# Two smaller transfers at two places of the experts' ring, and merged load semaphores, in a hybrid-layer kernel

## The chip, the cores and the metric

The kernel is one program on one core of one Trainium2 chip. The metric is the device time of one execution in microseconds (us), as the median over several runs. The time before is 1412.0 us, the median of 3 runs (1411.06, 1412.0 and 1415.34).

## The reference, cut to what matters

One token sequence of 256 rows by 1024 columns in float32 goes through a hybrid layer and then through two conv/pool layers. The first block computes a norm, an input projection, two attention branches, gates and an output projection; then the routed experts; then a gated projection of a side input.

```python
def hybrid_layer(x, p_i, ...):
    proj = rmsnorm(x, g_mix) @ w_in                  # q, k, v, latents, two gates
    q_a, k_a, v_a, c_q, c_kv, k_pe, gate_a, gate_b = split(proj)
    y_a = moba_attention(rope(norm(q_a)), rope(norm(k_a)), v_a)
    q_b = rmsnorm(c_q) @ w_uq;  kv = rmsnorm(c_kv) @ w_ukv
    y_b = causal_attention(norm_rope(q_b), norm_rope(k_b), v_b)
    x = x + (sigmoid(gate_a) * (y_a @ w_branch_a) + sigmoid(gate_b) * (y_b @ w_branch_b)) @ w_out
    x = x + routed_experts(rmsnorm(x, g_ffn), w_router, ...)   # top 4 of 32 experts
    return x + sigmoid(rmsnorm(x, g_ple) @ w_ple_gate) * (p_i @ w_ple_proj)

def expert_block(xb, e):
    gu = xb @ w_gate_up[e] + b_gate_up[e]            # 1024 x 2048 weights
    g, u = clip(gu[:, :1024]), clip(gu[:, 1024:])
    return ((u + 1.0) * g * sigmoid(1.702 * g)) @ w_down[e] + b_down[e]   # 1024 x 1024 weights
```

The second block takes a vector `c` through a projection (`w_ada_2`) and uses the result as shift, scale and gate of two further layers.

## The kernel before, in words

**Three phases share one SBUF ring.** In phase 1 (attention and its projections) SyncE, called SP in the profile, loads weight chunks of about 1 MB into `ring` (10 slots, L477), each once the chunk ten places back is used (`chunk_used1`). The order of the chunks is a list written out by hand: q, k, lat and v, two chunks each, then twelve chunks `ada0`, then the gates `ga0` to `gb1`, and so on. Small weights are issued on the same SP queue between the chunks: the router's weights `wr` after chunk 3 (L486), `wuq` and `wukv` after chunk 7 (L488, L489).

**Phase 2 is the experts.** All 32 experts are run in order, each on up to 64 token slots. An expert's weights are six groups of 2 MB: four of `w_gate_up` (two rows of 128 x 2048 each) and two of `w_down` (four rows of 128 x 1024 each). They go through 8 bins (`bin2`), six of them in `ring` and two in `arena`. SP loads group k when group k - 8 is used (`chunk_used2`); `ring2[bin]` counts landings. Four experts make a "quad" of `PER_QUAD` = 24 groups, and the loops of SP and TensorE (PE) have one body a quad, so group 23 of a quad is the second `w_down` group of its fourth expert. Before the first expert, SP fills all eight bins (L495, L498) and then issues 16 small transfers HT to HT (`ada_moved(1)`, L469); then it waits for `chunk_used2`. The matmuls of the experts are all in the helper `side_by_side` (L1790), the transposes of the hidden columns are L1855, `scatter` is L1784.

**Phase 3** (from about 1170 us) is the gated projection and the two conv/pool layers.

**Early in phase 1, VectorE (DVE) runs one fixed order.** After the low parts of the first weight chunks (`w1_low`, L894), it waits for `wr_in` and multiplies `wr` by a gain (L907), then builds `cwide` (L910, L913), the low part of the chunk (lat, 1), and then, for q and k, mean squares (L928, L930, L932), scaling by a power that GpSimd (POOL) computes (L938 waits for L569), and rope (L945 to L952). `q_ready` and `k_ready` are signalled by L952. The low parts of (v, 0) and (v, 1) come between L932 and L938 of q. PE, in its own fixed order, does the projections with split weights (L1547, L1548, L1553), then four `ada` chunks (L1563), the transposes of q and of k (L1511, eight each), more `ada`, the product with `wuq` (L1606), more `ada`, and the product with `wukv` (L1614). ScalarE (ACT) moves the `wukv` product out of PSUM (L681, two halves), and only then PE scores the first head (L1627) and DVE starts its copy L989.

```python
            dve.wait_ge(s["wr_in"], 16)
            dve.wait_ge(s["c_sigmoid"], 1)
            V.tensor_tensor(wr[:], wr[:], colA[:, A_FFN:A_FFN + KC].unsqueeze(2).to_broadcast([P, KC, E]), ALU.mult
                            ).then_inc(s["wr_gained"], 1)
```

Of the kernel before, what the change touches and what calls it, by code (L numbers as in the profile page):

```python
# [6 lines left out]
P = 128  # L7
# [21 lines left out]
GROUPS = 6  # L29
BINS = 8  # L30
# [61 lines left out]
def build(nc, t, out):  # L92
# [8 lines left out]
    with ctx:  # L101
# [139 lines left out]

        names = """x0_in x1_in ident_in mix_in const_in vec_in gain_in wuq_in wukv_in wr_in bias_in p_in inv_in wpool_in
        out_stored dve_step pow_in pow_out tables_done
        x_sums col_highs col_lows w1_highs w1_lows t1_highs mod1_full mod1_moved c_sigmoid cwide_zero cwide_ready q_ready k_ready mlaq_ready mlak_ready
        s_full s_free scored prob_done t_full t_free pv_done y_done
        gates_open merged_done half_out x_half wr_gained ffn_sums fT_high fT_low rt_full lg_ready mask_done expd pos_full
        tok_highs tok_lows routed
        ada_out ada_in chunk_used1 chunk_used2 chunk_used3
# [3 lines left out]
        pads_set ple_sums ple_sig x_cols x_ready  # L252
        l_sums l_rdiag l_pooled l_gp_sig l_ga_sig l_gpb_full l_gpb_moved l_conv l_diag l_yhalf l_ysum l_tmp l_step
# [195 lines left out]
        def _(sp):  # L449
# [22 lines left out]
            for n, (src, a, b) in enumerate(chunks1):  # L472
                if n == used1("ada0") + SLOTS1 + 1:
                    ada_moved(0)
                if n >= SLOTS1:
                    sp.wait_ge(s["chunk_used1"], n - SLOTS1 + 1)
                sp.dma_start(slot1(n, a, b), src).then_inc(ring1[n % SLOTS1], 16)  # L477
                if n == 1:
                    for row, i, r in rows:
                        sp.dma_start(vec_rows[r:r + row.shape[0], i, :], row).then_inc(s["vec_in"], 16)  # L480
                    for dst, gain in ((g_mq, t["moba_q_norm"]), (g_mk, t["moba_k_norm"]), (g_lq, t["mla_q_norm"]),
                                      (g_lk, t["mla_k_norm"]), (b_rt, t["b_router"])):
                        sp.dma_start(dst, gain[0].partition_broadcast(P)).then_inc(s["gain_in"], 16)
                if n == 3:
                    sp.dma_start(const[:, P:NCONST], t["consts"][:, P:NCONST]).then_inc(s["const_in"], 16)
                    sp.dma_start(wr[:], t["w_router"][0].rearrange("(k p) n -> p k n", p=P)).then_inc(s["wr_in"], 16)  # L486
                if n == 7:
                    sp.dma_start(wuq, t["w_uq"][0].rearrange("(k p) n -> p k n", p=P)).then_inc(s["wuq_in"], 16)  # L488
                    sp.dma_start(wukv, t["w_ukv"][0]).then_inc(s["wukv_in"], 16)  # L489

            def load(e, s):
                q, two = s % GROUPS, bin2(s)
                if q < 4:
                    src = gu_v[ds(e, 1), q].rearrange("e p k n -> (e p) k n")
                    sp.dma_start(two, src).then_inc(ring2[s % BINS], 16)  # L495
                else:
                    src = dn_v[ds(e, 1), q - 4].rearrange("e p j n -> (e p) j n")
                    sp.dma_start(two.rearrange("p a (b n) -> p (a b) n", b=2), src).then_inc(ring2[s % BINS], 16)  # L498

# [17 lines left out]
            ada_moved(1)  # L517
            for k in range(BINS, PER_QUAD):
                sp.wait_ge(s["chunk_used2"], k - BINS + 1)
                load(k // GROUPS, k)  # L520
# [24 lines left out]
        def _(pool):  # L545

            G.memset(cwide[:], 0.0).then_inc(s["cwide_zero"], 1)
            for a in [s[n] for n in ("scatT_done", "gu_used", "sc_used", "hidT_ready")] + movedL:
# [50 lines left out]
            for z, n in ((U, PAD), (Z, 2), (WA, PAD), (WB, PAD)):  # L599
                G.memset(z[:, :, 0:n], 0.0).then_inc(s["pads_set"], 1)  # L600
            pool.dma_start(invw, t["inv_windows"]).then_inc(s["inv_in"], 16)
# [13 lines left out]
        def _(act):  # L615
# [3 lines left out]
            act.dma_start(gain8[:], t["g_ffn"][0].rearrange("(p k) -> p k", k=KC)).then_inc(s["gain_in"], 16)  # L619
            act.wait_ge(s["cwide_zero"], 1)  # L620
            A.activation(st[:, 126:127], cwide[:, 0, 0:1], ACT.Square)
# [198 lines left out]
            for l in range(LAYERS):  # L820
# [9 lines left out]
                p = filledL(act, l, "up")  # L830
                act.wait_ge(s["pads_set"], 4)
                A.copy(U[:, :, PAD:W3], flat(p).rearrange("p (a b) -> p a b", a=4)).then_inc(movedL[p], 1)
# [33 lines left out]
        def _(dve):  # L866
# [37 lines left out]
            power()  # L904
            dve.wait_ge(s["wr_in"], 16)
            dve.wait_ge(s["c_sigmoid"], 1)
# [4 lines left out]
            join()  # L911
            dve.wait_ge(s["cwide_zero"], 1)
            V.tensor_copy(cwide[:, :, ADA_COLS - 1], cact).then_inc(s["cwide_ready"], 1)  # L913
# [412 lines left out]

            dve.wait_ge(s["pads_set"], 4)
            gains_diagonal(0)
# [32 lines left out]
            for l in range(LAYERS):  # L1361
# [35 lines left out]
                lmoved("up")  # L1397
                dve.wait_ge(s["pads_set"], 4)

# [100 lines left out]
        def _(pe):  # L1500
# [99 lines left out]
            moved(pe, "latT")  # L1600
            pe.wait_ge(s["wuq_in"], 16)
            for h in range(HALVES):
# [6 lines left out]
            ada_parts(0, 8, 12)  # L1609
            pe.wait_ge(s["wukv_in"], 16)  # L1610
            for h in range(HALVES):
# [199 lines left out]
            extra = pe.value_load(nextra[0:1, 0:1], min_val=0, max_val=ROUNDS - 1)  # L1811
            def pair_of_experts(i, s0, loaded):
                for e in range(2):
# [9 lines left out]
                    for k in range(KC):  # L1823
# [36 lines left out]
                    for f in range(2):  # L1860
                        w = loaded(s0 + e * GROUPS + 4 + f).rearrange("p a (b n) -> p (a b) n", b=2)
# [4 lines left out]
            with pe.Fori(0, extra * QUADS + QUADS) as i:  # L1866
                def loaded(k):
                    pe.wait_ge(ring2[k % BINS], i * (16 * PER_QUAD // BINS) + 16 * (k // BINS + 1))
                    return bin2(k)

                pair_of_experts(i * 2, 0, loaded)
                pair_of_experts(i * 2 + 1, 2 * GROUPS, loaded)
            pe.wait_ge(s["y_ready"], extra * E + (E + FIRST))
# [175 lines left out]
```

## Time and profile before

| | |
|---|---|
| median of 3 runs | 1412.0 us |
| profiled execution, its time | 1410.93 us |
| profiled execution, its span (first to last instruction) | 1408.6 us |
| mean granted TensorE clock | 0.985 of full speed |
| PE matmul busy | 1334.3 us (95%) |
| DVE / ACT busy | 481.8 us / 317.9 us |
| DMA, mean over the span | 354 GB/s |

The profile is of one execution. The profile page cuts the span in 40 slices of 35.2 us and gives for each the busy share of every engine, the granted TensorE clock and what the DMA engines moved; the other views list instructions in order of time, waits, or busy times by stretch.

### The profile page before, as it was taken

The page shows a single profiled execution, that of the slowest core. Times are in us where ns is not written, and L with a number is a line of the kernel's source. Part 1 is how long each engine was busy: PE and PEld are TensorE (multiplying, and loading weights), DVE is VectorE, ACT ScalarE, POOL GpSimd, SP SyncE. Part 2 cuts the span into 40 slices and gives each one's busy share as a digit, 9 for nine tenths or more (in the row PEclk, how much of TensorE's full clock was granted, in tenths as well). Part 3 has the DMA queues.
Part 4 walks back from the last instruction along what each step waited for, and adds up shares of the span by engine and source line. Part 5 has one row for each costly group of instructions (what it writes and reads, how often), then busy time and mean ns, then how long its engine had stood idle before and what let it go on. Part 6 is the DMA issues. An engine that isn't in the chain of part 4 may idle for free.

```text
span 1408.6 us, 16632 instructions
## 1 busy us (share of the span) xinstructions
PE 1334.3 (95%) x6784; PEld 710.5 (50%) x6784; DVE 481.8 (34%) x702; ACT 317.9 (23%) x432; POOL 36.1 (3%) x50
## 2 busy tenths in 40 slices
PE   8989999999999999989899999998999999999998
PEld 5658866334334333333333333333333336898997
DVE  3676675112112211211112111121111216766764
ACT  4254633011111110101101011010110105533631
POOL 2110100000000000000000000000000000000000
PEclk9999999999999999999999999999999999999999
DMA  9992397999999999999999999999999997355440
GB/s 327 387 329 94 107 377 327 419 428 427 430 427 428 429 427 429 428 429 428 429 429 429 429 428 429 428 429 428 429 429 427 429 419 269 127 180 183 165 139 30
DMA packets 77263, 498.75 MB, mean 354 GB/s; under 512 B 7127, under 2 KB 8618, under 8 KB 52650
## 3 DMA queue, kind: packets, MB, share of 16 engines
q1 hardware_dynamic: 76090, 496.06, 86.1%
q0 software_dynamic: 704, 2.10, 0.5%
q8 instruction: 26, 0.43, 0.1%
q10 hardware_dynamic: 432, 0.07, 0.0%
q14 instruction: 11, 0.09, 0.0%
HBM read 497.06 MB, written 1.05 MB: 354 GB/s over the span
## 4 chain that ended last, share of the span: by engine, by line
PE 60%; DMA 25%; DVE 6%; ACT 2%; issue 1%; POOL 0%; DVEq 0%; SPq 0%; POOLq 0%; ACTq 0%
PE ps L1790 32%; DMA ring<-in_w_gate_up_dram 24%; PE ps L1526 4%; PE ps L1528 4%; PE ps L1527 4%; PE ps L1784 3%; PE ps L1771 1%; PE ps L1974 1%; PE ps L1855 1%; PE ps L1794 1%; ACT arena L764 1%; PE ps L1547 1%; PE ps L1548 1%; PE ps L1553 1%; DVE ring_low L894 1%
## 5 line engine op out<-in xcount | busy, mean ns | idle before, releaser
L1790 PE MATMUL ps<-ring,arena 128*64 128x512 f32 x2304 | 521.6, 604 | 30.9 <-DMA ring<-in_w_gate_up_dram 20.1
L1790 PEld LDWEIGHTS ps<-ring,arena 128*64 128x64 f32 x2304 | 160.7, 138 | 364.8 <-issue 306.7
L1790 PE MATMUL ps<-arena 128*64 128x512 f32 x768 | 175.0, 608 | 4.0 <-ACT arena L764 3.3
L1254 DVE TENSOR_SCALAR arena<-ps 128x512 f32<-128x512 f32 x32 | 22.1, 691 | 344.6 <-PE ps L1790 344.6
L757 ACT ACTIVATE arena<-arena 128x512 f32<-128x512 f32 x32 | 20.2, 630 | 494.2 <-DVE arena L1254 494.2
L1790 PEld LDWEIGHTS ps<-arena 128*64 128x64 f32 x768 | 53.7, 140 | 115.8 <-issue 104.2
L1213 DVE TENSOR_SCALAR esel<-const 128x128 fp32r<-128x128 f32 x49 | 12.6, 285 | 283.4 <-ACT arena L768 145.4
L768 ACT COPY arena<-ps 64x512 f32<-64x512 f32 x64 | 37.1, 580 | 244.1 <-PE ps L1790 243.7
L1528 PE MATMUL ps<-arena_highs,w_low 128*128 128x256 f32 x320 | 89.8, 281 | 0.0
L1233 DVE TENSOR_TENSOR X<-X,ps 128x1024 f32<-128x1024 f32 x34 | 41.4, 1218 | 121.2 <-PE ps L1784 121.2
L1784 PE MATMUL ps<-arena 128*128 128x512 f32 x136 | 67.2, 618 | 1.3 <-ACT arena L768 1.3
L1771 PE MATMUL ps<-pick,tok_high 128*128 128x128 f32 x272 | 63.1, 280 | 0.0
L1526 PE MATMUL ps<-arena_highs,ring_highs 128*128 128x256 f32 x224 | 62.9, 281 | 0.0
L1527 PE MATMUL ps<-HT_r,ring_highs 128*128 128x256 f32 x224 | 62.6, 280 | 0.0
L1771 PE MATMUL ps<-pick,tok_low 128*128 128x128 f32 x272 | 62.0, 274 | 0.0
L1528 PEld LDWEIGHTS ps<-arena_highs,w_low 128*128 128x128 f32 x320 | 60.2, 188 | 0.0
L1277 DVE TENSOR_TENSOR w_low<-ring,ring_highs 128x2048 fp32r<-128x2048 f32 x26 | 58.3, 2285 | 1.0 <-POOL st L569 0.8
L1771 PEld LDWEIGHTS ps<-pick,tok_high 128*128 128x128 f32 x272 | 51.5, 192 | 13.7 <-issue 13.7
L777 ACT CAST ring_highs<-ring 128x2048 fp32r<-128x2048 f32 x26 | 48.3, 1920 | 22.2 <-PE ps L1528 22.2
L1771 PEld LDWEIGHTS ps<-pick,tok_low 128*128 128x128 f32 x272 | 51.6, 192 | 0.0
L1784 PEld LDWEIGHTS ps<-arena 128*128 128x128 f32 x136 | 23.1, 189 | 44.9 <-issue 42.7
L1548 PE MATMUL ps<-ring_low,arena 128*128 128x512 f32 (+1 forms) x112 | 45.4, 405 | 0.0
(301 smaller groups left out, 1640.1 us busy)
## 6 DMA issues: line engine op xcount, KB each, us to landing
ring<-in_w_gate_up_dram SPq DMA_DIRECT2D x96, 2048.0 KB, 31.1
ring<-in_w_down_dram SPq DMA_DIRECT2D x48, 2048.0 KB, 34.7
arena<-in_w_gate_up_dram SPq DMA_DIRECT2D x32, 2048.0 KB, 32.0
ring<-in_w_in_dram SPq DMA_DIRECT2D x38, 1024.0 KB, 7.2
arena<-in_w_down_dram SPq DMA_DIRECT2D x16, 2048.0 KB, 33.7
ring<-in_w_ada_dram SPq DMA_DIRECT2D x24, 1024.0 KB, 10.8
ring<-in_w_out_dram SPq DMA_DIRECT2D x12, 1024.0 KB, 7.1
ring<-in_w_ple_gate_dram SPq DMA_DIRECT2D x4, 1024.0 KB, 26.8
```

The costliest lines, as they stand in the source:

```text
L768: last = A.copy(yslot[g][at:at + CAP, :], ps[at:at + CAP, 5, :])
L777: A.copy(high_of(m), slot3(n)).then_inc(s["w_highs"], 1)
L1233: V.tensor_tensor(X[:, h, :], X[:, h, :], flat(pair), ALU.add).then_inc(s["sc_used"], 1)
L1254: V.tensor_scalar(glu, ps[:, 0, :], LIMIT, None, ALU.min).then_inc(s["g_ready"], 1)
L1277: V.tensor_tensor(slot3(m + 1, w_low), slot3(m + 1), high_of(m).bitcast(fp32), ALU.subtract).then_inc(s["w_lows"], 1)
L1526: T.matmul(out, lhs[0], rhs[0], start=first, stop=False, skip_group_check=True)
L1527: T.matmul(out, lhs[0], rhs[1], start=False, stop=False, skip_group_check=True)
L1528: return T.matmul(out, lhs[1], rhs[0], start=False, stop=last, skip_group_check=True)
L1548: T.matmul(o, colT[0][:, row, at], low[:, k, :], start=False, stop=False, skip_group_check=True)
L1771: return T.matmul(ps[:, 2 + j, k % 4 * P:k % 4 * P + P], part[:, h, k, :], pick[:, h].rearrange("p e n -> p (e n)"), start=first, stop=h = ...
L1784: last = T.matmul(ps[:, bank + g, :], scat[:, h, g, :], yslot[g], start=True, stop=True)
L1790: last = T.matmul(ps[at:at + CAP, bank, :], lhsT, w(g), start=False, stop=stop)
```

## The change: what it does

**The first refill.** Group 8 of the first quad (2 MB) is loaded by two transfers of 1 MB. The first one, for the first half of the bin, waits for a new semaphore `half_used`, which PE raises after the first half of group 0; the second one waits for `chunk_used2` >= 1, as the whole did. PE waits for the first half (`half_in`) and for `ring2[0]` before group 8.

**The last group of every quad.** Group 23 is loaded by two transfers of 1 MB, issued one behind the other, the first counted by `tail_half`, the second by `ring2[7]`. PE waits for `tail_half` before the first two of its four rows and for `ring2[7]` before the last two. There are 8 quads, so 8 such pairs.

**Merged semaphores.** `wr_in`, `wuq_in` and `wukv_in` become one semaphore, `small_in`, on which all three loads count and for which every reader waits until 48. `cwide_zero` and `pads_set` become `cleared` (the readers of the pads wait for 5 in place of 4). `fT_low`, which nobody used, is dropped.

```diff
                 if n == 3:
-                    sp.dma_start(wr[:], t["w_router"][0].rearrange("(k p) n -> p k n", p=P)).then_inc(s["wr_in"], 16)
+                    sp.dma_start(wr[:], t["w_router"][0].rearrange("(k p) n -> p k n", p=P)).then_inc(s["small_in"], 16)
                 if n == 7:
-                    sp.dma_start(wuq, t["w_uq"][0].rearrange("(k p) n -> p k n", p=P)).then_inc(s["wuq_in"], 16)
-                    sp.dma_start(wukv, t["w_ukv"][0]).then_inc(s["wukv_in"], 16)
+                    sp.dma_start(wuq, t["w_uq"][0].rearrange("(k p) n -> p k n", p=P)).then_inc(s["small_in"], 16)
+                    sp.dma_start(wukv, t["w_ukv"][0]).then_inc(s["small_in"], 16)
...
+                    rows = two.rearrange("p a (b n) -> p (a b) n", b=2)
+                    if s == PER_QUAD - 1:
+                        sp.dma_start(rows[:, 0:2, :], src[:, 0:2, :]).then_inc(tail_half, 16)
+                        sp.dma_start(rows[:, 2:4, :], src[:, 2:4, :]).then_inc(ring2[s % BINS], 16)
+                    else:
+                        sp.dma_start(rows, src).then_inc(ring2[s % BINS], 16)
...
             ada_moved(1)
-            for k in range(BINS, PER_QUAD):
+            early = gu_v[BINS // GROUPS, BINS % GROUPS]
+            sp.wait_ge(s["half_used"], 1)
+            sp.dma_start(bin2(BINS)[:, 0, :], early[:, 0, :]).then_inc(s["half_in"], 16)
+            sp.wait_ge(s["chunk_used2"], 1)
+            sp.dma_start(bin2(BINS)[:, 1, :], early[:, 1, :]).then_inc(ring2[0], 16)
+            for k in range(BINS + 1, PER_QUAD):
                 sp.wait_ge(s["chunk_used2"], k - BINS + 1)
                 load(k // GROUPS, k)
...
-            dve.wait_ge(s["wr_in"], 16)
+            dve.wait_ge(s["small_in"], 48)
             dve.wait_ge(s["c_sigmoid"], 1)
...
-            pe.wait_ge(s["wuq_in"], 16)
+            pe.wait_ge(s["small_in"], 48)
...
-            pe.wait_ge(s["wukv_in"], 16)
+            pe.wait_ge(s["small_in"], 48)
...
+                        elif s0 + e + k == 0:
+                            last.then_inc(s["half_used"], 1)
...
                         for j in range(4):
+                            if j == 2 and m == PER_QUAD - 1:
+                                tail(m)
                             last = side_by_side(5, hidT[:, j * P + f * CAP:j * P + f * CAP + CAP],
```

**Place 1: DVE early in phase 1.** The rows are the instructions of VectorE in program order, around the gain of the router's weights; before:

```order
L894 TENSOR_TENSOR ring_low<-ring,arena_58 128x1664 [waits w1_highs]
L907 TENSOR_TENSOR wr<-wr,colA 128x256 [waits c_sigmoid,wr_in,pow_out]
L910 TENSOR_TENSOR st<-st,colB 128x8
L913 COPY cwide<-st 128x8 [waits cwide_zero,dve_step]
L894 TENSOR_TENSOR ring_low<-ring,arena_59 128x1664 [waits const_in,w1_highs,tables_done]
L928 TENSOR_TENSOR arena<-arena 128x1024 [waits moved1_2]
```

and of the change:

```order
L906 TENSOR_TENSOR ring_low<-ring,arena_58 128x1664 [waits w1_highs]
L919 TENSOR_TENSOR wr<-wr,colA 128x256 [waits c_sigmoid,small_in,pow_out]
L922 TENSOR_TENSOR st<-st,colB 128x8
L925 COPY cwide<-st 128x8 [waits cleared,dve_step]
L906 TENSOR_TENSOR ring_low<-ring,arena_59 128x1664 [waits const_in,w1_highs,tables_done]
L940 TENSOR_TENSOR arena<-arena 128x1024 [waits moved1_2]
```

Nothing has moved; the second row waits for another semaphore, which also counts the two loads that SP issues after the next four weight chunks:

```order
L486 DMA wr<-in_w_router_dram 128x8x32
L477 DMA ring<-in_w_in_dram 128x4x416 x2
L477 DMA ring<-in_w_in_dram 128x4x512 x2
L488 DMA arena<-in_w_uq_dram 128x2x768
L489 DMA arena<-in_w_ukv_dram 128x1024
```

**Place 2: SP before the first refill.** The rows are SP's transfers after the last bin is filled; before:

```order
L495 DMA arena<-in_w_gate_up_dram 128x4096
L469 DMA HT<-HT 6x128 [waits ada_out]
L469 DMA HT<-HT 6x128 x15
L495 DMA ring<-in_w_gate_up_dram 128x4096 [waits chunk_used2] x2
L498 DMA ring<-in_w_down_dram 128x4096 [waits chunk_used2] x2
```

and of the change:

```order
L497 DMA arena<-in_w_gate_up_dram 128x4096
L469 DMA HT<-HT 6x128 [waits ada_out]
L469 DMA HT<-HT 6x128 x15
L527 DMA ring<-in_w_gate_up_dram 128x2048 [waits half_used]
L529 DMA ring<-in_w_gate_up_dram 128x2048 [waits chunk_used2]
L497 DMA ring<-in_w_gate_up_dram 128x4096 [waits chunk_used2]
L505 DMA ring<-in_w_down_dram 128x4096 [waits chunk_used2] x2
```

The two halves stand behind the same 16 small transfers as the whole did.

**Place 3: PE at the end of a quad.** The rows are PE's matmuls of the two `w_down` groups of the fourth expert; before:

```order
L1790 MATMUL ps<-arena 64x512 [waits ring2_6,hidT_ready]
L1790 MATMUL ps<-arena 64x512 x7
L1790 MATMUL ps<-arena 64x512 [waits ring2_7]
L1790 MATMUL ps<-arena 64x512 x7
L1866 ISA
```

and of the change:

```order
L1802 MATMUL ps<-arena 64x512 [waits ring2_6,hidT_ready]
L1802 MATMUL ps<-arena 64x512 x7
L1891 ISA
L1802 MATMUL ps<-arena 64x512 [waits tail_half]
L1802 MATMUL ps<-arena 64x512 x3
L1802 MATMUL ps<-arena 64x512 [waits ring2_7]
L1802 MATMUL ps<-arena 64x512 x3
L1883 ISA
```

The last group's eight listed matmuls are now two times four, each four behind a wait of its own.

## Rows read from the trace of the kernel before

**Rows 1.** The profile page: DMA rate in 40 slices of 35.2 us

```profile
GB/s 327 387 329 94 107 377 327 419 428 427 430 427 428 429 427 429 428 429 428 429 429 429 429 428 429 428 429 428 429 429 427 429 419 269 127 180 183 165 139 30
```

**Rows 2.** Busy time by stretch (its columns are the first row)

```profile
core 0: us, PE busy (x) PEld busy (x) DVE busy (x) ACT busy (x) POOL busy (x), PEclk, DMA share, GB/s
40.00:72.00 32.00, 32.00 (x188) 19.82 (x190) 17.31 (x20) 5.50 (x9) 4.13 (x3) 1.00 1.05 387
234.00:253.00 19.00, 18.82 (x93) 9.30 (x86) 9.80 (x33) 3.89 (x6) 0.76 (x1) 1.00 1.01 429
253.00:256.00 3.00, 3.00 (x14) 0.81 (x15) 1.22 (x1) 0.00 (x0) 0.00 (x0) 1.00 1.05 361
640.00:1140.00 500.00, 467.18 (x2137) 177.59 (x2135) 89.82 (x143) 55.91 (x85) 0.00 (x0) 0.98 1.01 428
```

**Rows 3.** The chain that ended last, at the last expert (start us, us, what)

```profile
1114.64 34.19 DMA ring<-in_w_gate_up_dram
1148.88 3.68 PE ps L1790 x16
...
1156.97 8.28 PE ps L1790 x32
```

**Rows 4.** SP's transfer of wukv in time, and its landing

```profile
24.47 1.18 SPq L489 DMA_DIRECT2D arena<-in_w_ukv_dram  x1
...
DMA to landing us min/median/max: 12.4/12.4/12.4
```

**Rows 5.** DVE in order of time, 31 to 59 us

```profile
31.98 0.43 DVE L907 TENSOR_TENSOR wr<-wr,colA 128x256 f32<-128x256 f32 x1 [1.25 <-ACT st L663]
...
37.07 0.17 DVE L932 TENSOR_SCALAR st<-st 128x16 f32<-128x16 f32 x1
38.14 2.29 DVE L894 TENSOR_TENSOR ring_low<-ring,HN_r 128x2048 fp32r<-128x2048 f32 x1 [0.89 <-ACT HN_r L644]
...
53.34 1.23 DVE L938 TENSOR_TENSOR arena<-arena,st 128x1024 f32<-128x1024 f32 x1 [3.01 <-POOL st L569]
...
57.19 1.22 DVE L952 TENSOR_TENSOR arena<-arena 128x1024 f32<-128x1024 f32 x1
```

**Rows 6.** PE in order of time, 43 to 80 us

```profile
43.83 0.40 PE L1547 MATMUL ps<-HN_r,arena 128*128 128x512 f32 x1
...
58.58 1.96 PE L1511 MATMUL ps<-const,arena 128*128 128x128 f32 x16
...
73.85 3.70 PE L1614 MATMUL ps<-arena 128*128 128x512 f32 x8
79.62 0.46 PE L1627 MATMUL ps<-HN 64*128 64x128 f32 x2 [2.07 <-ACT arena L681]
```

**Rows 7.** ACT in order of time: the move of the wukv product

```profile
77.35 2.12 ACT L681 ACTIVATE arena<-ps,st 128x1024 f32<-128x1024 f32 x2
```

**Rows 8.** Stretches without and after PE work (columns as in rows 2)

```profile
77.60:79.60 2.00, 0.00 (x0) 0.01 (x1) 0.02 (x1) 2.00 (x3) 0.00 (x0) 1.00 1.05 386
81.00:84.00 3.00, 3.00 (x9) 2.32 (x8) 2.96 (x7) 2.91 (x6) 0.00 (x0) 0.50 1.05 386
...
1147.70:1148.80 1.10, 0.00 (x0) 0.00 (x0) 0.00 (x0) 0.00 (x0) 0.00 (x0) 1.00 1.01 432
1149.00:1152.00 3.00, 3.00 (x16) 0.93 (x16) 0.00 (x0) 0.00 (x0) 0.00 (x0) 1.00 1.01 431
```

**Rows 9.** SP and PE around the first refill

```profile
237.03 11.26 SPq L469 DMA_DIRECT2D HT<-HT  x16
248.54 3.77 SPq L495 DMA_DIRECT2D ring<-in_w_gate_up_dram  x2
...
244.84 7.09 PE L1790 MATMUL ps<-ring,arena 128*64 128x512 f32 x32
```

**Rows 10.** SP's transfer of the last expert's last group: issue, and landing

```profile
L498 SPq DMA_DIRECT2D arena<-in_w_down_dram x1: 333/333/333, 1123.6 to 1123.6; - x1
...
DMA to landing us min/median/max: 35.1/35.1/35.1
```

More of the change, by code:

```diff
@@ L251, in build @@
         y_ready sc_ready sc_used
-        pads_set ple_sums ple_sig x_cols x_ready
+        cleared ple_sums ple_sig x_cols x_ready
         l_sums l_rdiag l_pooled l_gp_sig l_ga_sig l_gpb_full l_gpb_moved l_conv l_diag l_yhalf l_ysum l_tmp l_step
@@ L545, in _ @@
         def _(pool):
-            G.memset(cwide[:], 0.0).then_inc(s["cwide_zero"], 1)
+            G.memset(cwide[:], 0.0).then_inc(s["cleared"], 1)
             for a in [s[n] for n in ("scatT_done", "gu_used", "sc_used", "hidT_ready")] + movedL:
@@ L599, in _ @@
             for z, n in ((U, PAD), (Z, 2), (WA, PAD), (WB, PAD)):
-                G.memset(z[:, :, 0:n], 0.0).then_inc(s["pads_set"], 1)
+                G.memset(z[:, :, 0:n], 0.0).then_inc(s["cleared"], 1)
             pool.dma_start(invw, t["inv_windows"]).then_inc(s["inv_in"], 16)
@@ L619, in _ @@
             act.dma_start(gain8[:], t["g_ffn"][0].rearrange("(p k) -> p k", k=KC)).then_inc(s["gain_in"], 16)
-            act.wait_ge(s["cwide_zero"], 1)
+            act.wait_ge(s["cleared"], 1)
             A.activation(st[:, 126:127], cwide[:, 0, 0:1], ACT.Square)
@@ L830, in _ @@
                 p = filledL(act, l, "up")
-                act.wait_ge(s["pads_set"], 4)
+                act.wait_ge(s["cleared"], 5)
                 A.copy(U[:, :, PAD:W3], flat(p).rearrange("p (a b) -> p a b", a=4)).then_inc(movedL[p], 1)
@@ L911, in _ @@
             join()
-            dve.wait_ge(s["cwide_zero"], 1)
+            dve.wait_ge(s["cleared"], 1)
             V.tensor_copy(cwide[:, :, ADA_COLS - 1], cact).then_inc(s["cwide_ready"], 1)
@@ L1325, in gains_diagonal @@
                                 gp.unsqueeze(3).to_broadcast([P, 4, 2, P]), ALU.mult).then_inc(s["l_diag"], 1)
-            dve.wait_ge(s["pads_set"], 4)
+            dve.wait_ge(s["cleared"], 5)
             gains_diagonal(0)
@@ L1397, in _ @@
                 lmoved("up")
-                dve.wait_ge(s["pads_set"], 4)
+                dve.wait_ge(s["cleared"], 5)
                 def shifted(a, g0, by):
@@ L1811, in _, with pair_of_experts @@
             extra = pe.value_load(nextra[0:1, 0:1], min_val=0, max_val=ROUNDS - 1)
-            def pair_of_experts(i, s0, loaded):
+            def pair_of_experts(i, s0, loaded, tail=None):
                 for e in range(2):
@@ L1866, in _, with whole @@
             with pe.Fori(0, extra * QUADS + QUADS) as i:
+                def whole(k):
+                    pe.wait_ge(ring2[k % BINS], i * (16 * PER_QUAD // BINS) + 16 * (k // BINS + 1))
                 def loaded(k):
[L1868 removed]
+                    if k == BINS:
+                        pe.wait_ge(s["half_in"], 16)
+                    if k == PER_QUAD - 1:
+                        pe.wait_ge(s["tail_half"], i * 16 + 16)
+                    else:
+                        whole(k)
                     return bin2(k)
                 pair_of_experts(i * 2, 0, loaded)
[L1872 removed]
+                pair_of_experts(i * 2 + 1, 2 * GROUPS, loaded, whole)
             pe.wait_ge(s["y_ready"], extra * E + (E + FIRST))
```

13 lines of the change are left out of this document (7 added, 6 removed).

## The prediction, made before the run

> **What bounds the kernel now.** I read the profile page first, for what each stretch of time is limited by. From its eighth slice on the DMA rate stands at 419 to 430 GB/s for 26 slices [rows 1]; the busy times by stretch say the same, with a DMA share of 1.01 between 640 and 1140 us while PE is busy 467 of 500 us [rows 2]. So the experts are bound by their weights: 2 MB (2.097 MB) at 428.8 GB/s are 4.89 us a group. The chain that ended last runs through it: a transfer of 34.2 us from issue to landing, 3.7 us of matmuls behind it, the activation, and the two `w_down` groups of the last expert at 1156.97 [rows 3]. What this says for the change: the end of the experts is the start of the stream plus its bytes; a delay before the stream starts comes through in full, and an earlier issue inside it brings something only where the queue would have run empty. Before 230 us the kernel is a chain of DVE, ACT and PE, so there the views by engine in order of time count.
>
> **The first refill: nothing.** SP issues 16 small transfers from 237.03 to 248.29 and then the first refill at 248.54 [rows 9]. PE starts group 0 at 244.84; 7.09 us cover two groups, so half of group 0 is done at 246.6 and the whole at about 248.4 [rows 9]. So the first half could be asked for at 246.6, but SP is free only at 248.3: 0.24 us earlier, not 1.8. Nor does the queue need it: it streams at 429 GB/s until 253 [rows 2], 4.5 us after the issue, with the bins still ahead; in the 3 us after that it moves the 16 small transfers and goes on.
>
> **The last group of a quad: nothing either.** The last expert's last group is issued at 1123.6 and lands 35.1 us later, at 1158.7 [rows 10]. PE starts on the group ahead of it at 1156.97, and 8.28 us cover both [rows 3], so it comes to the last one about 1160.8, some 2 us after the landing. Half a group landing earlier changes no wait; had PE waited there, the half would be worth 1.8 us, once. In the other seven quads the stream sets the pace anyway. The added waits stand in a stretch with PE to spare.
>
> **What the smaller transfers cost.** The first refill and seven of the eight tails lie in the stream ahead of the last expert's gate_up group: 8 groups whose contiguous piece for a partition falls from 16 KB to 8 KB. The nearest rows are the stream of 16 KB pieces at 428 to 429 GB/s and that of 40 to 72 us, at a DMA share of 1.05, in transfers of 1 MB with pieces of 2 KB: 387 GB/s [rows 2]. If all of the difference is due to transfers of 1 MB, a split group costs 2.097 MB x (1/387 - 1/428.8) = 0.53 us, eight of them 4.2 us. If it is due to the pieces, a piece of 2 KB takes 16 x 2048 / 387 = 84.7 ns on its engine and one of 16 KB 611 ns, which makes 9.5 ns fixed and 0.0367 ns a byte; 8 KB pieces then cost 9.5 x 8 more ns for each group on an engine, 0.08 us, and eight groups 0.6 us. The 16 small transfers decide between the two: they stand in 253 to 256 us, where the rate is 361 in place of 428.8 GB/s [rows 2], which is 0.2 MB or 0.47 us for all 16, 0.03 us each. I take 0.5 us, with ends at 0 and 4.2.
>
> The Trainium skill (DMA: Bandwidth & Descriptors, the section on the anatomy of one DMA, for transfers that GpSimd issues) gives each transfer a fixed cost of about 2 us beside its bytes, and says that most of it is the wait for the write's receipt. If the queue stood still for it, eight more transfers would cost 16 us, an estimate from that page; the row of the 16 small transfers speaks against it.
>
> **The merged semaphore: a late DVE.** This is the part that moves the time. DVE multiplies `wr` at 31.98 us, after 1.25 us of waiting for ACT [rows 5]. In the changed kernel it waits there for `wuq` and `wukv` too. SP issues `wukv` at 24.47 and it lands 12.4 us later, at 36.9 [rows 4]. DVE is late by 4.9 us. Following it down its order:
> - L932 moves from 37.07 to 42.0. Behind it the low part of (v, 0) had waited 0.89 us for ACT; now it doesn't, and starts at 42.15 in place of 38.14 [rows 5]: late by 4.0 us. It ends at 44.45. PE wants it at 43.83 [rows 6] and loses 0.6 us.
> - The q chain and the k chain behind it have no slack (L938 at 53.34 waits for POOL, which waits for DVE [rows 5], so all of it moves). `k_ready`, at 57.19 + 1.22 = 58.4, comes at 62.4.
> - PE's 16 transposes of q and k start at 58.58 and take 1.96 us [rows 6], so k's eight are wanted at 59.5. PE stands from about 60.2 to 62.5 and is late by 3.0 us; the 0.6 us are inside that.
> - From there PE works without a gap to the end of the `wukv` product, 73.85 + 3.70 = 77.55 [rows 6]. ACT takes its second half at 77.35 + 1.06 = 78.4 [rows 7], so 0.85 us are free. Late by 2.15 us.
>
> Then the clock. After the 2.07 us without matmuls before 79.62 [rows 6] the granted clock fell from 1.00 (2.4 GHz) to 0.50 (1.2 GHz) for a stretch that held 81 to 84 us [rows 8]; after 1.1 us without work, at 1147.7, it stayed at 1.00 [rows 8]. The new gap is 2.3 us, longer than the one that was followed by a fall, so I expect one, behind 62.5, where PE's work is what is waited for. At half speed, 3 to 3.6 us do the work of 1.5 to 1.8: 1.65 us more. Late by 3.8 us at L1627.
>
> Behind L1627 the kernel runs as a chain into the start of the stream, with no transfer on it that has a time of its own; all of the 3.8 us arrive. `wuq` itself is wanted at 65, `cwide` at 55, both long there. The other merges change no wait: the five increments of `cleared` come in the same order.
>
> **The sum.** 3.0 + 1.65 - 0.85 + 0.5 = 4.3 us. Against the profiled execution's own 1410.93 us (span 1408.6 and 2.3 around it) this is 1415.2. That execution stands 1.1 us below the median of the three runs, so against the median: 1412.0 + 4.3 = 1416.3 us, 0.30% up. A measurement of this kernel can tell about 0.3%, or 4.2 us, from no change: the forecast is a slower kernel by just what can be told.
>
> **The rivals.**
> - No fall of the clock behind the new gap. For it: PE does transposes and small matmuls there, not what it did before 79.62. Against it: the gap is longer. 2.15 + 0.5: 1414.7 us. Chance 0.2.
> - The late DVE is caught up somewhere before 230 us (a wait for a transfer on the chain that I took for one of PE). For it: the DMA queue is as full between 40 and 72 us as among the experts [rows 2]. Against it: PE has no idle in that stretch. 1412.5 us, 0.1.
> - The halves pay, the other side: if the queue did run empty before the first refill and PE did wait for the last landing, 1.8 us come back at each. This decides only from an issue at 246.6, which SP can't make, and from a landing after 1160.8. With the late DVE 1412.2 us, without it 1408.4. Together 0.05.
> - Every further transfer holds the queue for a fixed time, 0.53 us by the stretch of 1 MB transfers. Against it: the 16 small ones at 0.03 us each [rows 2]. 3.8 + 4.2: 1420 us. 0.05. (The page's fixed cost, above, is of this kind.)
>
> The forecast itself, 1415.3 to 1417.3, has 0.6. Half of it lies on each side of 4.2 us. Slower by over 0.3%: 0.3 + 0.05 and a little of the others' tails, 0.38. Within 0.3%: 0.3 + 0.2 + 0.1 and most of the halves, 0.59. Faster: 0.03. For 8 in 10 the range takes in the rival without the fall of the clock and leaves the catching up and the 1 MB case outside: 1413.8 to 1417.8.
>
> **What the profile of the changed kernel would show.** DVE's gain of `wr` starts at 36.9, ended by the transfer of `wukv`. PE has an idle of about 2.3 us before the transposes of k, ended by DVE, and a stretch at 0.50 after it. L1627 starts at 83.4. The first expert's matmuls start at 248.7 and the first halves are issued with 0.5 us between them, at 252. The stream holds 428 GB/s and PE has no wait for the tail halves. I am wrong if `wr`'s gain isn't late, if PE's gap before k's transposes is under 1 us, or if the first expert starts within 1 us of 244.8.

## The result, and the profile after

The changed kernel takes 1417.6 us in the median of 8 runs, the kernel before 1412.0 us: 1.0041 times as long, with a 95% interval of 1.0032 to 1.0051. By the ratio that is 5.8 us more (4.5 to 7.2); the two medians are 5.6 us apart. 1416.3 us was forecast; the time lies in the range, and beyond the 0.3% on which the chances were split. The profiled execution took 1415.24 us (span 1413.0), the shortest of the eight; against that of before it is 4.3 us more.

DVE in order of time, which answers to [rows 5]:

```profile
37.66 0.42 DVE L919 TENSOR_TENSOR wr<-wr,colA 128x256 f32<-128x256 f32 x1 [6.48 <-DMA arena<-in_w_ukv_dram]
...
42.78 2.29 DVE L906 TENSOR_TENSOR ring_low<-ring,HN_r 128x2048 fp32r<-128x2048 f32 x1
44.98 2.30 DVE L906 TENSOR_TENSOR ring_low<-ring,ring_low 128x2048 fp32r<-128x2048 f32 x1
47.87 1.22 DVE L950 TENSOR_TENSOR arena<-arena,st 128x1024 f32<-128x1024 f32 x1 [0.58 <-POOL st L581]
...
62.52 1.23 DVE L964 TENSOR_TENSOR arena<-arena 128x1024 f32<-128x1024 f32 x1
```

The gain of `wr` (now L919) waits 6.48 us for `wukv` and is 5.7 us late, not 4.9. Further down stands a wait that was not there before: 0.58 us for GpSimd's power (L581). k's last step is 5.3 us late. The issue of `wukv` with its landing, and GpSimd's power behind the start of DVE's subtraction at 42.78:

```profile
L489 SPq DMA_DIRECT2D arena<-in_w_ukv_dram x1: 1194/1194/1194, 24.8 to 24.8; - x1
...
DMA to landing us min/median/max: 12.8/12.8/12.8
```

```profile
42.95 4.88 POOL L581 TENSOR_TENSOR st<-st,const 128x16 f32<-128x16 f32 x1 [10.18 <-DVE st L944]
```

PE in order of time, which answers to [rows 6]:

```profile
63.80 1.09 PE L1523 MATMUL ps<-const,arena 128*128 128x128 f32 x8 [1.88 <-DVE arena L964]
64.82 3.35 PE L1575 MATMUL ps<-ring,cwide 128*6 128x512 f32 x16
68.11 1.06 PE L1523 MATMUL ps<-const,arena 128*128 128x128 f32 x6
69.10 1.90 PE L1575 MATMUL ps<-ring,cwide 128*6 128x512 f32 x16
...
79.84 3.70 PE L1626 MATMUL ps<-arena 128*128 128x512 f32 x8
84.83 0.46 PE L1639 MATMUL ps<-HN 64*128 64x128 f32 x2 [1.30 <-ACT arena L693]
```

The gap ahead of k's transposes is there, ended by DVE. Behind it, sixteen matmuls take 3.35 us and the next sixteen of the same kind 1.90. The stretches say why (columns as in [rows 2]):

```profile
62.00:63.70 1.70, 0.00 (x0) 0.00 (x0) 1.67 (x2) 0.97 (x1) 0.00 (x0) 1.00 1.02 382
64.50:67.50 3.00, 3.00 (x20) 0.60 (x18) 1.49 (x5) 1.01 (x1) 1.01 (x1) 0.60 1.06 389
```

After a gap of 1.88 us without matmuls the granted clock was 0.60 of full speed on average over the next stretch: most of it at 1.2 GHz in place of 2.4. PE is 4.3 us late at 63.80 (59.5 before), 6.0 at the `wukv` product, 5.2 at L1639 (L1627 before). The gap is shorter than the 2.3 us forecast, since PE itself comes 2.3 us late to q's transposes (60.83 against 58.58).

SP and PE at the first refill, and the chain of waits at the last expert, for [rows 9] and [rows 3]:

```profile
241.89 11.25 SPq L469 DMA_DIRECT2D HT<-HT  x16
253.19 0.44 SPq L527 DMA_DIRECT2D ring<-in_w_gate_up_dram  x1
253.68 0.99 SPq L529 DMA_DIRECT2D ring<-in_w_gate_up_dram  x1
```

```profile
1119.85 34.61 DMA ring<-in_w_gate_up_dram
...
1154.50 3.68 PE ps L1802 x16
...
1162.49 7.11 PE ps L1802 x32
```

PE starts the first expert at 249.72, 4.9 us late; the two halves are issued 0.49 us apart. From there to the last expert's last `gate_up` group are 904.8 us in place of 904.0 (1148.88 - 244.84). 4.9 + 0.7 = 5.6 us, as much as between the medians. The last `w_down` groups took 7.11 us in place of 8.28, 1.2 us less, which is why these two profiled executions differ by 4.3 us only. That the sum meets the difference of the medians so exactly is partly luck: in nine profiles of versions without this wait at the head of DVE's chain (before, and runs 1 and 6 to 12 below) the first expert starts between 244.3 and 247.8 us, and in the five with it between 247.9 and 250.7, 3.5 us later in the mean.

### The profile page after: what moved, and what is told of

The parts are those of the page before. It is cut to its first block, busy times and chain, and to the rows that moved or that the text cites. A ratio compares the mean times of both kernels' runs of the same rounds, so it can differ in the third digit from the quotient of the medians.

```text
span 1413.0 us, 16663 instructions
## 1 busy us (share of the span) xinstructions
PE 1333.1 (94%) x6784; PEld 709.0 (50%) x6784; DVE 481.9 (34%) x702; ACT 318.4 (23%) x432; POOL 37.9 (3%) x50
## 4 chain that ended last, share of the span: by engine, by line
PE 58%; DMA 27%; DVE 5%; ACT 2%; issue 1%; POOL 0%; DVEq 0%; SPq 0%; POOLq 0%; ACTq 0%
PE ps L1802 29%; DMA ring<-in_w_gate_up_dram 24%; PE ps L1538 4%; PE ps L1540 4%; PE ps L1539 4%; PE ps L1796 3%; DMA arena<-in_w_gate_up_dram 2%; PE ps L1783 1%; PE ps L1999 1%; PE ps L1869 1%; PE ps L1559 1%; ACT arena L776 1%; PE ps L1806 1%; PE ps L1560 1%; PE ps L1565 1%
```

## The experiments

Fifteen kernels ran, each beside the kernel before on the same chip; where two of them are compared, it is by their ratios to it. "First expert" is the start of its matmuls in the profile (244.84 before); "stream" is from there to the last expert's last `gate_up` group (904.0 before).

**1. `wr` counted on its own, halves kept.**

```diff
-            dve.wait_ge(s["small_in"], 48)
+            dve.wait_ge(s["wr_in"], 16)
```

The load of `wr` counts on `wr_in` too, and PE waits for the other two at 32. The first half's landing is counted on `small_in` in place of `half_in`, behind those two.

> The changed kernel, with `wr` counted on a semaphore of its own again and both sets of halves kept. Theory (the late DVE makes nearly all of the loss): DVE's gain of `wr` is back at about 32 us, the first expert starts at about 244.8, and only the halves' cost in the stream is left, 0.7 us by the changed kernel's chain: 1412.7 us, 1.0005 times before. Rival (the split transfers make the loss, 0.53 us for each of eight): it stays at 1416 to 1417.6. Anything between says in what shares.

Measured: 1.0014 (1.0005 to 1.0023), 2.0 us over before, the rest of the 5.8 gone. DVE's gain is back at 33.21 with 1.26 us of waiting for ACT. Stream 904.6. What is over the expected 0.7 lies ahead of the first expert (246.97); in this profile PE is 1.9 us late from its first projection on, which run 6 takes up.

**2. The merged semaphore alone, no halves.**

```diff
-            dve.wait_ge(s["wr_in"], 16)
+            dve.wait_ge(s["small_in"], 48)
```

> The kernel before, with only the three semaphores of `wr`, `wuq` and `wukv` merged, and no halves. Theory: 4.9 us at the first expert and nothing in the stream: 1416.9 us, 1.0035 times before. Rival (the split transfers make the loss): 1412 to 1413.4. If the theory holds, this run and that with `wr` on its own add up to the whole, 5.6 us.

Measured: 1.0037 (1.0023 to 1.0050), 5.3 us. First expert 249.76, stream 903.9: all of it comes before the stream. Theory held. That this run and run 1 add up to the whole did not come true: 5.3 + 2.0 = 7.3 us against 5.8 (their intervals leave room for it). Its PE rows:

```profile
64.34 1.09 PE L1511 MATMUL ps<-const,arena 128*128 128x128 f32 x8 [2.69 <-DVE arena L952]
65.36 1.90 PE L1563 MATMUL ps<-ring,cwide 128*6 128x512 f32 x16
...
78.73 3.70 PE L1614 MATMUL ps<-arena 128*128 128x512 f32 x8
```

```profile
65.40:68.40 3.00, 3.00 (x27) 1.04 (x30) 1.16 (x4) 1.31 (x2) 1.01 (x1) 1.00 1.05 386
```

A longer gap, 2.69 us, and no fall of the clock behind it: 1.00 in the stretch from 65.40 us on. So the length of a gap alone did not tell whether a fall follows. And without a fall, L1627 is 4.1 us late here (83.73), the first expert 4.9: as late as in the changed kernel, where L1639 was 5.2 us late with the fall.

**3. Four filling matmuls ahead of k's transposes.**

```diff
+                if name == "kTa":
+                    keep_busy(6, 4)
```

> The changed kernel, with four matmuls into an unused bank placed on PE between the transposes of q and those of k, about 1.9 us of work where PE idles. Theory (1.65 us of the delay come from the fall of the clock behind this idle): the granted clock stays at 1.00 in 63 to 69 us, the `wukv` product is late by 4.3 in place of 6.0 us, and the time is 1417.6 - 1.65 = 1415.9. Rival (after 60 us DVE or ACT set the pace, and PE's speed there is free): the same as the changed kernel, 1417.6. If the clock falls in spite of the filling, 1417.6 or above as well, and the granted clock shows it.

Measured: 1.0035 (1.0021 to 1.0048), 4.9 us: inconclusive, and a poor test, since the four took 3.6 us (61.70 to 65.30) and outlasted the gap: k was ready at 64.48. In its profile the clock did not fall (1.00 from 66 to 69 us), and still the first expert starts at 250.68, 5.8 us late.

**4. Two of them.** The same edit with `keep_busy(6, 2)`.

> The changed kernel, with two filling matmuls in place of the earlier run's four (those took 2.7 us and outlasted the gap of 1.9 us), so that PE is done with them before k's rotation is. Theory (the fall of the clock behind this gap costs 1.65 us that arrive at the end): in executions in which it fell, 1.65 us come back; as one of the two profiles of merged kernels without a filling shows no fall, on average 0.8 us: 1417.6 - 0.8 = 1416.8, and no fall in the profile behind the transposes of k. Rival (what PE loses there is made up before 245 us): 1417.6, with the first expert at 249.7 in the profile whatever the clock did at 65 us.

Measured: 1.0024 (1.0016 to 1.0033), 3.4 us over before, where the changed kernel has 5.8. The profile:

```profile
60.88 1.88 PE L1518 MATMUL ps<-const 128*128 128x512 f32 x4
63.71 1.09 PE L1523 MATMUL ps<-const,arena 128*128 128x128 f32 x8 [0.94 <-DVE arena L964]
64.73 1.90 PE L1575 MATMUL ps<-ring,cwide 128*6 128x512 f32 x16
...
78.11 3.70 PE L1628 MATMUL ps<-arena 128*128 128x512 f32 x8
83.10 0.46 PE L1641 MATMUL ps<-HN 64*128 64x128 f32 x2 [1.30 <-ACT arena L693]
```

k's transposes start at about the same time as in the changed kernel (63.71 against 63.80), and the `wukv` product 1.7 us earlier (78.11 against 79.84). From the one to the other are 14.40 us here, 14.39 in run 2, which had no fall either, and 16.04 in the changed kernel: the fall costs 1.6 us at this place. That the two matmuls prevented it is not shown, since run 2 had none without them. First expert 247.86, 3.0 us late. Whether what is gained at 83 us arrives there can't be read from single profiles: from L1639 (L1627, L1641) to the first expert are 164.8 us here, 164.9 in the changed kernel, 165.2 in the kernel before, 166.0 in run 2 and 166.2 in run 3. The ratios do speak for it: they are 2.4 us apart, more than the 0.8 I expected, and 1.6 lies within what the intervals leave. In what share of the changed kernel's executions the clock falls stays open; of the three profiles with this wait and no filling matmuls (the changed kernel, runs 2 and 5) one has the fall.

**5. The low part of (v, 0) in two instructions.**

```diff
-                    w1_low("v", 0)
+                    w1_low("v", 0, part=0, of=2)
+                    w1_low("v", 0, part=1, of=2)
```

> The changed kernel, with DVE's low part of (v, 0) in two instructions of half the size. In three profiles of kernels with the late DVE, GpSimd's power took 4.88 us where it takes 2.9 in the kernel before; there it starts 0.8 us ahead of DVE's 2.29 us subtraction, here 0.17 us behind its start. Theory (GpSimd's access stands until the DVE instruction that is under way ends): the power takes 2.9 + about 1.0, 3.9 us, and the step of q behind it is not held up by it. Rival (both engines share evenly while both work): 4.9 us still, since DVE works as long as before. The time itself: 1416 to 1418, it can't be told by one execution.

The line of GpSimd's power, in the changed kernel and then in this one (min/median/max of its two instructions):

```profile
L581 POOL TENSOR_TENSOR st<-st,const x2: 2894/3889/4884, 43.0 to 55.7; 128x16 f32<-128x16 f32 x2
```

```profile
L581 POOL TENSOR_TENSOR st<-st,const x2: 2893/3354/3815, 42.6 to 54.8; 128x16 f32<-128x16 f32 x2
```

4.88 us became 3.81 in the one execution of this version (1415.3 us), and the step of q behind it starts without a wait:

```profile
42.40 2.37 DVE L906 TENSOR_TENSOR ring_low<-ring,HN_r 128x1024 fp32r<-128x1024 f32 x2
44.69 2.28 DVE L906 TENSOR_TENSOR ring_low<-ring,ring_low 128x2048 fp32r<-128x2048 f32 x1
46.89 1.21 DVE L950 TENSOR_TENSOR arena<-arena,st 128x1024 f32<-128x1024 f32 x1
```

Both durations fit GpSimd, started 0.17 us behind a DVE subtraction, standing until that one instruction ends (2.1 us and 1.0 us later) and then taking its 2.9 us; that would give 5.0 and 3.9. DVE does as much work as before, and a fair share between the two would have left 4.9. The Trainium skill (SBUF — State Buffer, two separate sides) has VectorE and GpSimd share a pair of ports under an exclusive lock held for a whole instruction, whichever starts first. This trace agrees for GpSimd behind DVE. For the other order it does not. In the kernel before, GpSimd starts first:

```profile
37.33 2.91 POOL L569 TENSOR_TENSOR st<-st,const 128x16 f32<-128x16 f32 x1 [4.81 <-DVE st L932]
```

and DVE's subtraction, from 38.14, takes its usual 2.29 us, 2.1 of them beside it [rows 5].

**6. Four small matmuls behind PE's first transposes,** in the kernel of run 1.

```diff
+            for _ in range(4):
+                T.matmul(ps[:, 6, 0:P], ident, ident, start=True, stop=True)
```

> The changed kernel with `wr` on its own semaphore, as the run before, and four small matmuls of `ident` by `ident` into an unused bank put on PE behind its first 16 transposes, where it idles for about 1 us. The profile of this kernel without them showed the q projection taking 15.9 us where the kernel before took 14.0, as if PE had run at half speed for its first 4 us. Theory (a fall of the clock in that gap, in some executions): the projection takes 14.0 us, the time loses the 1.8 us that were not accounted for: 1411.2 + 0.7 = 1411.9, against 1413.7 without the filling. Rival (the slow start comes from something else, such as the first transfer of weights or loading of code): 1413.7, and the projection still takes 16 us in the profile.

Measured: 1.0000 (0.9991 to 1.0009), 2.0 us less than without; the two intervals overlap a little (run 1: 1.0005 to 1.0023). The first stretch of the q projection, in run 1 and in this one:

```profile
9.40:14.00 4.60, 4.60 (x7) 2.06 (x8) 0.38 (x2) 3.63 (x6) 0.00 (x0) 1.00 0.55 173
```

```profile
9.40:14.00 4.60, 4.60 (x11) 2.02 (x12) 0.17 (x1) 3.66 (x6) 0.00 (x0) 1.00 0.48 146
```

Seven matmuls in place of eleven in the same time, behind 1.1 us without work, though the clock column says 1.00 in both: the slow start is seen in the count, not in the granted clock. Over the whole projection it is 15.87 us against 13.97. It stands in 5 of 13 profiles without the filling (six or seven matmuls), the changed kernel's among them, and in none of 4 with it; what makes it, no run shows. In the changed kernel DVE's wait covers it (q's transposes were 2.3 us late there, k's no later for it). The gain is in the median only. In the profile of this run the first expert starts at 247.77, later than in run 1: ACT's high part of (ga0, 0) waited for its transfer until 73.73 us (72.18 in the kernel before), and this holds up L1641.

**7. Every group in two transfers of 1 MB, by rows.**

```diff
-                    sp.dma_start(two, src).then_inc(ring2[s % BINS], 16)
+                    for a in range(2):
+                        sp.dma_start(two[:, a:a + 1, :], src[:, a:a + 1, :]).then_inc(ring2[s % BINS], 16)
```

The groups of `w_down` are split in the same way, and PE waits for twice the count; so too in runs 9 and 10.

> The kernel before, with each of its 192 groups of 2 MB loaded by two transfers of 1 MB that split the rows of a partition, as the change does for nine groups: pieces of 8 KB. The change's eight such groups cost 0.6 to 0.7 us in the stream, 0.08 us each. Theory (pieces of 8 KB are dearer, or each further transfer costs 0.08 us): some 184 groups x 0.08 = 15 us: 1426, 1.0105 times before. Rival of the prediction (0.53 us for each further transfer): 1412 + 97 = 1509. Rival (the 0.7 us seen is an accident of the two executions, splitting is free): 1412.

Measured: 1.0108 (1.0092 to 1.0123), 15.2 us. Stream 918.3, so 14.3 more for some 184 groups, 0.078 each.

**8. Every group in one transfer, pieces of 8 KB.**

```diff
-        gu_v = t["w_gate_up"].rearrange("a e (p q k) n -> (a e) q p k n", q=4, k=2)
+        gu_v = t["w_gate_up"].rearrange("a e (k p q) n -> (a e) q p k n", q=4, k=2)
```

The rows of `w_down` are dealt in the same way.

> The kernel before, with each group of 2 MB in one transfer as before, but with the rows of the weights dealt to the partitions so that a partition's two halves of 8 KB are apart in memory. The weights stand in other rows than the computation wants, so the numbers it puts out are not the reference's; the work is the same. Theory (pieces of 8 KB are dearer, whatever the count of transfers): as the split by rows, 1425, 1.0100 times before, at 422 GB/s. Rival (the count of transfers costs 0.07 us each): 1411 to 1413, at 428 GB/s.

Measured: 1.0098 (1.0082 to 1.0113), stream 918.1: the same price with half the transfers. (With its rows dealt so, this kernel doesn't compute the layer; it is there for its time.)

**9. Two transfers by partitions, even and odd.**

```diff
+                    for a in range(2):
+                        sp.dma_start(two[a::2], src[a::2]).then_inc(ring2[s % BINS], 16)
```

> The kernel before, with each group in two transfers of 1 MB by partitions, the even ones and the odd ones, in pieces of 16 KB. The split into the first and the last 64 partitions ran at 217 GB/s, half the rate. Theory A (a transfer that touches 64 neighbouring partitions reaches half of what takes the data in SBUF): the odd-even split reaches all of it and runs at 428 GB/s, 1411 to 1413, and shows that the count of transfers is free. Theory B (a transfer of 64 pieces of 16 KB is dealt badly to the 16 engines, whichever partitions they are): about 2300 again.

Measured: 0.9999 (0.9989 to 1.0008). The three kernels' stretch of 640 to 1140 us, in the order of 7, 8 and 9:

```profile
640.00:1140.00 500.00, 459.39 (x2099) 173.56 (x2096) 89.84 (x147) 56.50 (x85) 0.00 (x0) 0.99 1.01 422
```

```profile
640.00:1140.00 500.00, 457.09 (x2103) 173.03 (x2099) 90.66 (x147) 56.66 (x85) 0.00 (x0) 0.99 1.01 422
```

```profile
640.00:1140.00 500.00, 465.32 (x2131) 176.83 (x2129) 89.77 (x143) 55.92 (x85) 0.00 (x0) 0.99 1.01 428
```

Pieces of 8 KB cost, 422 in place of 428 GB/s; 192 further transfers with pieces of 16 KB cost nothing that the median can tell. The stream of run 9 took 904.6 us, 0.6 more than before: at most 0.004 us a transfer.

**10. Two transfers by partitions, first and last 64.** As 9, with `two[a:a + 64]` for `a` in 0 and 64.

> The kernel before, with each group loaded by two transfers of 1 MB again, but split by partitions: 64 partitions each, whose pieces stay at 16 KB. Theory (the size of the pieces costs, not the count of transfers): no change, 1411 to 1413. Rival (the count of transfers costs): as much as the split by rows, 1426. Another: 64 partitions reach fewer engines or buffers' ports at a time and the stream slows by more than either.

Measured: 2312.7 us (2239.5 to 2340.2 in four executions), some 900 more. The rate in its stream:

```profile
640.00:1140.00 500.00, 320.96 (x1083) 107.18 (x1079) 46.06 (x73) 27.72 (x42) 0.00 (x0) 0.80 1.01 217
```

Half the rate, with the DMA engines as busy (1.01) as at 428 GB/s, for as many transfers of the same pieces as in 9. Only which partitions a transfer touches differs, so it is the neighbouring partitions. The Trainium skill (SBUF — State Buffer, the DMA port swizzle) says that partitions 0 to 63 cover 8 of 16 ports, for about 218 GB/s, and that bit 6 of the partition picks the other 8; by its formula even and odd partitions cover all 16 each. Both runs agree, with 217 and 428 GB/s.

**11. The merge kept, DVE's gain of `wr` and its wait behind k's rotation.**

```diff
-            dve.wait_ge(s["small_in"], 48)
             dve.wait_ge(s["c_sigmoid"], 1)
-            V.tensor_tensor(wr[:], wr[:], ...
...
             moba_ready(1, "k", "k_ready")
+            dve.wait_ge(s["small_in"], 48)
+            V.tensor_tensor(wr[:], wr[:], ...
```

> The changed kernel with its merged semaphore and its halves, and DVE's gain of `wr`, with the wait for all three weights, moved behind the last step of k's rotation (some 26 us later), where it is still long before its use. Theory (not the merge costs but the place of the wait, at the head of DVE's chain to q and k): DVE waits for no transfer, q and k are ready as before, only the halves' 0.7 us are left: 1412.5, 1.0005 times before, some 5 us less than the changed kernel. Rival (the merge costs elsewhere too, or DVE is later at lat by the gain): 1413.5 or above.

Measured: 0.9995 (0.9986 to 1.0004), 6.5 us less than the changed kernel. The merge and the halves are all there and the time is that of before: what costs is where the wait stands. (The gain's own 0.4 us moved out of DVE's chain with it.)

**12. ACT's high part of (ga0, 1) behind the `wukv` scalings,** in the kernel before.

```diff
-            w1_high("ga0", 1)
             for h in range(HALVES):
                 p = filled(act, f"kv{h}")
                 A.activation(kv[:, h, :], flat(p), ACT.Copy, scale=st[:, 2 + h:3 + h]).then_inc(moved1[p], 1)
+            w1_high("ga0", 1)
```

> The kernel before, with ACT's high part of (ga0, 1) moved behind its two scalings of the `wukv` product. This tests the slack of 0.85 us that I read on ACT ahead of L1627. Theory: ACT then waits for PE there, L1627 starts about 0.85 us earlier and the gap of PE before it falls from 2.07 to 1.2 us, short enough to keep the clock; as DVE is busy behind it the clock is worth little: 1412.0 - 0.85 = 1411.2 us. Rival (what starts behind L1627 is bound by DVE, or by the high part that now comes later): 1412.0 or up to 0.5 above.

Measured: 1.0008 (0.9999 to 1.0017). L1627 starts at 78.83 (79.62 before) and the first expert at 244.36 (244.84), and PE's gap before L1627 is 1.30 us in place of 2.07, so the slack of 0.8 us was there. The 0.5 us at the first expert are less than what executions of one version can differ by, and no median shows them. No gain.

**13. Two fillings and this order,** in the kernel before.

```diff
+            for _ in range(4):
+                T.matmul(ps[:, 6, 0:P], ident, ident, start=True, stop=True)
...
+                        keep_busy(4, 2)
                     pe.wait_ge(s["hid_ready"], n + 1)
```

> Meant to beat both: the kernel before, with the four small matmuls behind PE's first transposes, ACT's high part of (ga0, 1) behind its scalings of the `wukv` product, and two matmuls into bank 4 on PE ahead of its wait for `hid` in every second expert, where the clock fell ahead of the last expert's `w_down` in the kernel before (8.28 us for 32 matmuls, 7.11 where it did not fall). Expected: 0.4 us from ACT's order (244.84 to 244.36 at the first expert in its own run), up to 1.2 us at the last expert, up to 1 us at the start: 1409.5, 0.9988 times before. Rival (each of these falls happens in few executions): the same as before, 1411.

Measured: 0.9996 (0.9987 to 1.0005), no difference. The last `w_down` groups took 7.11 us in its profile; they did so in this and the two versions below, and 8.3 to 8.8 us in 7 of 13 profiles without that filling.

**14. That, with the gain of `wr` late, (ga0, 0) behind the `wuq` scalings, and three matmuls ahead of head 4's projection.**

```diff
+                    if h == 4:
+                        pe.wait_ge(s["t_free"], 3)
+                        keep_busy(1, 3)
```

> Meant to beat both: the version with the fillings, and besides: DVE's gain of `wr` behind k's rotation; ACT's high part of (ga0, 0) behind its two scalings of the `wuq` product, as that high part waited for its transfer until 72.2, 72.8, 73.1 and 73.7 us in four profiles and held up what is behind it; and three matmuls into bank 1 on PE before head 4's projection, where PE idles for 3.2 us and its clock was at half speed behind. Expected: 1410.5 - 1.0 (head 4) - 0.5 (the late transfer) = 1409.0, 0.9980 times before. Rival (DVE, busy for 4.7 to 4.9 of every 5 us between 80 and 110 us, sets the pace there): 1410.5.

Measured: 1409.3 us, 0.9982 (0.9973 to 0.9991): 2.5 us less than before, 8.3 less than the changed kernel. It beats both.

**15. That without head 4's three.**

> The version that beat both kernels, without the three matmuls ahead of head 4's projection. In its profile these waited for DVE until 99.1 us, the clock fell all the same and they took 4.5 us, so that DVE was late by 0.7 us at 106.8 where it had been early by 0.2. Theory (they only cost): 1409.3 - 0.9 = 1408.4, 0.9976 times before. Rival (they help in most executions, the profile is one of the others): 1410.0 or above.

Measured: 0.9995 (0.9986 to 1.0004). Theory fell: by the ratios the three matmuls are worth 1.8 us, though the two intervals overlap (14: 0.9973 to 0.9991), and although in the one profile with them they run long (4.5 us) and the clock falls. I can't say what they do in the other executions; none was profiled.

## Why the prediction was right and wrong

- **A late DVE moves the time, through the wait at `wr`'s gain.** Shown: by undoing the wait (1), by the merge alone (2), and by moving the wait with the gain that it guards (11). The route by k's transposes, the `wukv` product, ACT and L1627 is in the rows.
- **The step that failed is a size, the 3.0 us of the sum: "DVE is late by 4.9 us", the "late by 4.0 us" behind it, and with them "Late by 3.8 us at L1627".** DVE was late by 5.7 (5.3 to 6.4 in five profiles of kernels with this wait: the changed one and runs 2, 3, 4 and 5): `wukv` was issued at 24.79 and landed 12.8 us later, against 24.47 and 12.4 in the one execution that I read. And I took GpSimd's power at its 2.9 us of the trace of before, but a late DVE puts its start behind the start of a subtraction, where it takes 4.88 (5): 0.58 us more. So `k_ready` was 5.3 us late, not 4.0, and PE 4.3 at k's transposes, not 3.0; L1627 came 5.2 us late, not 3.8. A second reading was short without harm: PE was to lose 0.6 us at (v, 0), and was 1.4 us late at q's transposes in run 4, which had no slow start, and 2.3 in the changed kernel, which had one; the wait for k takes in both.
- **The fall of the clock, 1.65 us.** Its price is shown, 1.6 us (16.04 against 14.39 and 14.40), and that it came in the changed kernel's profile. My reason for it is refuted: I argued from the length of the gap, and the longest gap (2) had no fall behind it. What decides whether the clock falls stays open, so that the forecast fall came in the profile was in part luck.
- **ACT's slack, 0.85.** It was 0.8 (6.0 late becomes 5.2).
- **"All of the 3.8 us arrive."** Nearly: of 5.2 us, 4.9 do, and of 3.5 in (4), 3.0. But in (2) 4.1 us at L1627 became 4.9, and in (3) 4.9 became 5.8, so a single profile tells this part of the way to no better than about 1 us.
- **The halves are worth nothing, and cost 0.5.** The stream took 904.6 to 905.1 us in seven profiles with them and 903.9 to 904.0 in three without (before, 2 and 12), 0.8 us in the mean. The price per group, 0.08 us by the pieces, was right, and the count of transfers is all but free (7 to 9). In the medians it can't be told: runs 6 and 11 carry the halves and stand at 1.0000 and 0.9995. A small reading was off: half of the 8.28 us behind 1156.97 is 1161.1, not 1160.8, and with the first of the two groups at the lower clock PE came to the last one later still; the landing at 1158.7 is ahead of it all the same. That the halves would pay was not tried by an earlier issue of the first one; SP sent the 16 small transfers until 253.14, 0.05 us ahead of it, while PE had half of group 0 done at 251.5 (1.8 us behind 249.72): it was SP that was late, as I had argued.
- **The sum.** With the sizes of the changed kernel's profile: 4.3 + 1.7 - 0.8 - 0.3 + 0.7 = 5.6 us, in place of 4.3 (four of them are differences of late starts in one pair of profiles, so up to the first expert they add up whatever the cause). I had put my forecast on the 0.3% bound and half of its chance below; 3.0 became 4.3 and 0.5 became 0.7. That the profiled execution took 1415.24 us, where 1415.2 was worked out for it, is luck: its last `w_down` groups ran 1.2 us shorter, of which the sum knew nothing.

## What to carry over

Merging semaphores moves the strictest wait to the earliest reader: look up what each reader stands at the head of, and put the merged wait behind that engine's urgent work (11 cost nothing; the same merge at the head of a chain cost 5.3 us). Take a landing time that a step hangs on as at least half a microsecond uncertain, and ask of each engine that shares something with the late one in what order the two will now start. Where a chain rather than a transfer is the bound, a gap on PE can cost nearly as much again behind it (1.6 us behind 1.88 here, nothing behind 2.69), and one or two idle-time matmuls are a cheap test. Compare a point late in a chain over several profiles: the first expert's start moved by up to 3.5 us among versions without the late DVE.

## What the runs showed of the hardware

- GpSimd's 2.9 us power took 4.88 us when started 0.17 us behind the start of a 2.3 us DVE subtraction, and 3.81 behind one of half the size.
- Transfers of 64 neighbouring partitions moved 217 GB/s with the DMA engines fully busy; those of every second partition 428.
- PE's first projection ran 6 or 7 matmuls in place of 11 in 4.6 us in 5 of 13 executions, at a granted clock shown as 1.00; with four small matmuls in the gap ahead of it, it did so in none of 4.
